# Transposing the second half's normed x, q and k by DMA instead of by matmuls, in a fused decoder layer (sliding-window attention beside a Conformer convolution)

## The chip, the cores and the metric

The kernel runs on the 8 cores of one Trainium2 chip. Each core has a matrix engine (PE, with its weight loads as PEld), a vector engine (DVE), an activation engine (ACT), a general one (POOL) and SP, which only issues DMAs; POOL issues DMAs too. All DMAs of a core share 16 DMA engines. The metric is the device time of the slowest core, in microseconds (us). The sequence of 16384 tokens is cut into 8 pieces of 2048, one per core, each with the 128 tokens before it as a halo; no core waits for another.

## What is computed

The reference, cut to what matters (one layer, d_model 2048):

```python
h = rms_norm(x, pre_norm_g)
p = h @ w_in + b_in
q, k, v, g_attn, glu_val, glu_gate, g_conv = split(p)     # 1024, 128, 128, 1024, 1024, 1024, 1024 columns
q = partial_rope(q.reshape(B, S, 16, 64), cos, sin)
k = partial_rope(k.reshape(B, S, 2, 64), cos, sin)
attn = sliding_window_attention(q, k, v, sinks) * silu(g_attn)      # window 128
conv = conformer_conv(glu_val, glu_gate, ...) * silu(g_conv)
y = concat([attn, conv]) @ w_out + b_out
x = x + rms_norm(y, post_norm_g)
```

## The kernel before

A core's 2048 tokens are worked in two halves of 1024 tokens (`superblock(s)`, s = 0 and 1), each in 8 tiles of 128 tokens, j = 1 to 8. Every matmul contracts over the partitions, so x, once normed, must be transposed: the tile of 128 tokens by 2048 becomes 16 blocks of 128x128 in `XT1`. q and k must be transposed as well before the scores.

A half runs through these stages: the norm of x and its transposition; the products for q (`q_a`, two groups of 512 columns), k and v (`kv_a`); the attention gate (`gateA`, L899); the GLU products of the convolution with the attention units between them (from L944 on); the convolution's gate (L1157); the pointwise product (L1245); the output product (L1276) with the second norm (`o_fin`).

The order on each engine is the order in which the program writes its operations; every engine runs its own list in order. A small dependency tracker (`Ctx`) puts a semaphore wait ahead of an operation where a block of SBUF or a PSUM bank asks for it. DMAs are issued in program order too: SP issues the loads of x and of biases, the stores and shuffles of the convolution and all transposing DMAs, POOL issues weight loads and the stores of the output (they add to what lies in `out`, `accum_op`). In the profile POOL's DMAs are queue q0 and SP's are queue q1.

The stages that the change touches:

- **The second half's norm, inside the first half's output product.** The output product is 32 calls `o_call(j, n)` of 16 matmuls 128x512. After call 3, and then after the calls in `PB` (6, 8, 11, 13, 16, 18, 20, 22), `p1_step(t)` transposes tile t of the second half and norms tile t + 1. `p1_sq` (L527, ACT) sums the squares, `p1_n` (L538, L539, DVE) writes the normed bf16 tile `xn`, of which there is one buffer, and `p1_b` transposes it by 16 matmuls with an identity (L552, PE) into two banks, copied out by ACT (L559) and DVE (L562). x tiles are loaded into three buffers (`p1_load`, L514), the load for tile t + 3 being written behind `p1_a` of tile t + 1. Between these calls `o_fin(j)` norms a finished tile of y (L1294 on ACT, L1300 on DVE) and POOL stores it. Four stores and the weight loads for the second half's q follow each other on POOL's queue at the end of this stage.
- **The second half's q, k and v.** `q_a(0, j)` for 8 tiles (L664), `kv_a(j)` for 8 tiles (L626), `q_a(1, j)` for 8 tiles (L668). Each takes one of 8 PSUM banks in turn; DVE adds the bias (L671, L629), which frees the bank, and applies the rotary embedding (L604 to L615) into a bf16 buffer, of which q has 2 in this half. One tile later PE transposes that buffer, by `q_b` (4 matmuls, L685) or `kv_b` (2 matmuls, L641), and ACT copies it to `MIX` or `kT`.
- **Their loads.** q's bias (`bq1`, 128x1024 f32) is loaded by SP after the last `p1_step`; the bias for k and v (`bkv`, 128x256) after the code of `q_a(0, 8)`. The gate's first weights (`wga[0]`, 2 MB read) are issued by POOL into the buffer that held q's weights, as soon as `q_a(0, 8)` is through.

The first half already transposes its q by DMA: `q_d` (L678) hands SP a transposing DMA of 128x512 from the q buffer to `MIX`, and `att_d` one of 128x1024 for each attention unit.

Of the kernel before, what the change touches and what calls it, by code (L numbers as in the profile page):

```python
# [202 lines left out]
D = 2048  # L203
# [62 lines left out]
def build_program():  # L266
# [17 lines left out]
    with cx:  # L284
# [78 lines left out]
        def nbank():  # L363
            L = rot["list"]
            b = L[rot["i"] % len(L)]
            rot["i"] += 1
            return b
# [24 lines left out]
        s_cp = cx.dsem("cp")  # L392
        s_pw = [cx.dsem("pw%d" % i) for i in range(2)]
# [138 lines left out]
        def p1_n(s, j, n, bufs):  # L532
            xs, xns, gp = bufs
            xb = xs[n % len(xs)]
            xn = xns[n % len(xns)]
            sm = smp[n % 4]
            rsb = sm.ap[:, 1:2]
            cx.op('dve', lambda e: e.reciprocal(out=rsb, in_=rsb), R=[sm], W=[sm])  # L538
            cx.op('dve', lambda e: e.scalar_tensor_tensor(  # L539
                out=xn.ap, in0=xb.ap, scalar=rsb, in1=gp.ap, op0=ALU.mult, op1=ALU.mult),  # L540
                R=[xb, sm, gp], W=[xn])
            return xn
# [5 lines left out]
        def p1_b(s, j, xn):  # L548
            bA, bB = nbank(), nbank()
            for k in range(16):  # L550
                bb = bA if k < 8 else bB
                cx.op('pe', lambda e, k=k, bb=bb: e.transpose(  # L552
                    out=bank_bf[bb][:, (k % 8) * 128:(k % 8 + 1) * 128],
                    in_=xn.ap[:, k * 128:(k + 1) * 128], identity=ident_bf),
                    R=[xn, idn], W=[BK[bb]])
            xv = (XT0 if s == 0 else XT1).ap
            c0 = xcol(s, j)
            extra = xt_t[0] if s == 1 and j == 1 else []
            cx.op('act', lambda e: e.copy(  # L559
                out=xv[:, 0:8, c0:c0 + 128],  # L560
                in_=bank_bf[bA].rearrange("p (k n) -> p k n", n=128)), R=[BK[bA]], W=[xt_t[s][j].a] + extra)
            cx.op('dve', lambda e: e.tensor_copy(  # L562
                out=xv[:, 8:16, c0:c0 + 128],
                in_=bank_bf[bB].rearrange("p (k n) -> p k n", n=128)), R=[BK[bB]], W=[xt_t[s][j].b] + extra)
# [3 lines left out]
        def superblock(s):  # L568
# [12 lines left out]
            NQ = 4 if s == 0 else 2  # L581
# [56 lines left out]
            def kv_b(j, kb):  # L638
                bt = nbank()
                for g in range(2):  # L640
                    cx.op('pe', lambda e, g=g: e.transpose(  # L641
                        out=bank_bf[bt][:, g * 128:(g + 1) * 128], in_=kb.ap[:, g, :, :].rearrange("p a d -> p (a d)"),
                        identity=ident_bf), R=[kb, idn], W=[BK[bt]])
                cx.op('act', lambda e: e.copy(
                    out=kT.ap[:, :, j * 128:(j + 1) * 128],
                    in_=bank_bf[bt][:, 0:256].rearrange("p (g n) -> p g n", n=128)), R=[BK[bt]], W=[kT_t[j]])
# [34 lines left out]

            def q_b(g, j, b_):
                bt = nbank()
                for t in range(4):
                    cx.op('pe', lambda e, t=t: e.transpose(  # L685
                        out=bank_bf[bt][:, t * 128:(t + 1) * 128], in_=b_.ap[:, t * 128:(t + 1) * 128],
                        identity=ident_bf), R=[b_, idn], W=[BK[bt]])
                cx.op('act', lambda e: e.copy(
                    out=MIX.ap[:, 4 * g:4 * g + 4, (j - 1) * 128:j * 128],
                    in_=bank_bf[bt][:, 0:512].rearrange("p (t n) -> p t n", n=128)),  # L690
                    R=[BK[bt]], W=[mix_t[4 * g + t][j - 1] for t in range(4)])

            lag = []

            def later(f, depth=2):
                lag.append(f)
                while len(lag) > depth - 1:
                    lag.pop(0)()

            def drain():  # L700
                while lag:
                    lag.pop(0)()
# [168 lines left out]
            else:  # L871
                wq0, wq1 = nxt["wq"]
                for j in range(1, 9):
                    b_ = q_a(0, j, wq0)
                    later(lambda j=j, b_=b_: q_b(0, j, b_))
# [4 lines left out]
                for j in range(1, 9):  # L880
                    kb = kv_a(j)
                    later(lambda j=j, kb=kb: kv_b(j, kb))
            wga = [wload(w_in, 1280), None]
            for j in range(1, 9):
                b_ = q_a(1, j, wq1)
                if s == 0 and j < 3:
                    play(SEQ_B[j - 1])
                if s == 0:
                    q_d(1, j, b_)
                else:  # L890
                    later(lambda j=j, b_=b_: q_b(1, j, b_))
            wga[1] = wload(w_in, 1792)

            for c in range(8):
                for t2 in range(2):
# [10 lines left out]
                    drain()  # L906
# [442 lines left out]
            def p1_step(t):  # L1349
                if not more or t > 8:  # L1350
                    return
                p1_b(1, t, pend.pop(t))
                if t + 1 < 9:
                    pend[t + 1] = p1_a(1, t + 1, t, bufs)
                if t + 3 < 9:
                    p1_load(1, t + 3, t + 2, bufs)
# [158 lines left out]
```

How the kernel before makes its waits and increments, by code:

```python
            def run(e):  # L170
                for o in ops[eng_name]:
                    waits = o.waits
                    attach = None
                    if eng_name in ('dve', 'pool') and o.fn is not None and o.dma is None and waits:
                        attach = waits[-1]
                        waits = waits[:-1]
                    for d in waits:
                        if d[0] == 'eng':
                            e.wait_ge(esem[d[1]], ops[d[1]][d[2]].rank)
                        else:
                            e.wait_ge(d[1].sem, d[2])
                    if o.fn is None:
                        continue
                    ins = o.fn(e)
                    if attach is not None:
                        if attach[0] == 'eng':
                            ins._wait_ge(esem[attach[1]], ops[attach[1]][attach[2]].rank)
                        else:
                            ins._wait_ge(attach[1].sem, attach[2])
                    if o.dma is not None:
                        ins.then_inc(o.dma.sem, 16)
                    elif o.marked:
                        ins.then_inc(esem[eng_name], 1)
```

## Time and profile before

| what | value |
|---|---|
| median of 3 runs | 1062.01 us (1059.55 to 1062.65) |
| span of the profiled execution, slowest core (core 2) | 1058.9 us |
| spans of all cores | 1049.1 to 1058.9 us |
| PE busy | 1007.3 us (95%) |
| DVE busy | 545.9 us (52%) |
| ACT busy | 402.8 us (38%) |
| POOL busy | 215.1 us (20%) |
| queue q0 (POOL's DMAs) | 80.74 MB, 43.6% of 16 engines' span |
| queue q1 (SP's DMAs) | 74.85 MB, 27.4% of 16 engines' span |

The span runs from the first to the last instruction of the profiled execution; the run's own device time holds the span and a little around it, and the span lies 3.1 us under the median of the runs. Times in the trace are us from the start of the span. The second half's norm lies between 448 and 520, its q, k and v between 551 and 627, its gate from 627 on.

### The profile page before, as it was taken

The page shows a single profiled execution, that of the slowest core. Times are in us where ns is not written, and L with a number is a line of the kernel's source. Part 1 is how long each engine was busy: PE and PEld are TensorE (multiplying, and loading weights), DVE is VectorE, ACT ScalarE, POOL GpSimd, SP SyncE. Part 2 cuts the span into 40 slices and gives each one's busy share as a digit, 9 for nine tenths or more (in the row PEclk, how much of TensorE's full clock was granted, in tenths as well). Part 3 has the DMA queues.
Part 4 walks back from the last instruction along what each step waited for, and adds up shares of the span by engine and source line. Part 5 has one row for each costly group of instructions (what it writes and reads, how often), then busy time and mean ns, then how long its engine had stood idle before and what let it go on. Part 6 is the DMA issues. An engine that isn't in the chain of part 4 may idle for free.

```text
span 1058.9 us, 17240 instructions; the slowest of 8 cores (1049.1 to 1058.9 us)
## 1 busy us (share of the span) xinstructions
PE 1007.3 (95%) x6625; PEld 534.6 (50%) x6682; DVE 545.9 (52%) x921; ACT 402.8 (38%) x999; POOL 215.1 (20%) x216
## 2 busy tenths in 40 slices
PE   4899999898999999999999999989999899999996
PEld 2785445454555444445544644455566544444443
DVE  5475203576767294267545640146777638433334
ACT  4441123564565362045321221255665545302112
POOL 1180000244444400000000000013454450000000
PEclk9999999998999999999999999999999999999999
DMA  8968544598898889978597423376788976983435
GB/s 220 229 151 143 100 80 85 127 192 161 172 211 175 178 185 169 235 176 200 102 145 155 80 41 69 71 171 151 172 195 181 214 171 144 185 163 63 77 71 109
DMA packets 68402, 156.69 MB, mean 148 GB/s; under 512 B 45681, under 2 KB 46065, under 8 KB 57969
## 3 DMA queue, kind: packets, MB, share of 16 engines
q0 software_dynamic: 8928, 80.74, 43.6%
q1 hardware_dynamic: 59394, 74.85, 27.4%
q8 instruction: 54, 0.88, 0.3%
q14 instruction: 26, 0.21, 0.1%
HBM read 188.99 MB, written 36.83 MB: 213 GB/s over the span
## 4 chain that ended last, share of the span: by engine, by line
PE 68%; DVE 13%; ACT 7%; DMA 6%; issue 3%; POOL 2%; SPq 0%; ACTq 0%; DVEq 0%
PE psum L1276 19%; PE psum L899 10%; PE psum L1157 10%; PE psum L1245 5%; PE psum L668 5%; ACT arena L1057 5%; DMA arena<-arena 4%; PE psum L944 3%; PE psum L954 3%; DMA arena<-x_ext 2%; DVE arena L1044 2%; DVE psum L1036 2%; PE psum L664 2%; PE psum L651 2%; DVE arena L1082 2%
## 5 line engine op out<-in xcount | busy, mean ns | idle before, releaser
L1276 PE MATMUL psum<-arena 128*128 128x512 bf16 x939 | 207.2, 379 | 1.1
L1276 PEld LDWEIGHTS psum<-arena 128*128 128x128 bf16 x960 | 93.6, 98 | 111.4
L944 PE MATMUL psum<-arena 128*128 128x352 bf16 (+1 forms) x768 | 125.6, 318 | 0.0
L954 PE MATMUL psum<-arena 128*128 128x352 bf16 (+1 forms) x768 | 120.7, 310 | 0.0
L1057 ACT ACTIVATE arena<-psum,arena 128x128 f32<-128x128 f32 x256 | 94.0, 367 | 55.4 <-DVE arena L1047 37.3
L1157 PE MATMUL psum<-arena 128*128 128x512 bf16 x498 | 110.1, 379 | 1.2 <-issue 0.5
L899 PE MATMUL psum<-arena 128*128 128x512 bf16 x502 | 110.5, 379 | 0.5
L944 PEld LDWEIGHTS psum<-arena 128*128 128x128 bf16 x768 | 74.2, 100 | 44.6 <-issue 7.1
L1036 DVE COPY_PREDICATED psum<-arena,psum 128x1024 f32<-128x1024 uint16 x32 | 38.7, 1210 | 109.6 <-PE psum L1030 109.6
L954 PEld LDWEIGHTS psum<-arena 128*128 128x128 bf16 x768 | 75.1, 98 | 37.7
L1294 ACT ACTIVATE arena<-arena 128x2048 bf16<-128x2048 f32 x15 | 28.6, 1909 | 152.2 <-DVE arena L1279 152.2
L1071 POOL TENSOR_TENSOR arena<-arena 128x1024 bf16<-128x1024 f32 x32 | 60.5, 1890 | 119.4 <-DVE arena L1070 119.4
L1157 PEld LDWEIGHTS psum<-arena 128*128 128x128 bf16 x512 | 49.8, 98 | 61.4 <-issue 2.4
L1279 DVE TENSOR_TENSOR arena<-psum,arena 128x512 f32<-128x512 f32 x60 | 41.3, 689 | 76.2 <-PE psum L1276 66.8
L899 PEld LDWEIGHTS psum<-arena 128*128 128x128 bf16 x512 | 50.0, 98 | 59.9
L962 DVE SCALAR_TENSOR_TENSOR arena<-arena 128x352 bf16<-128x352 f32 (+1 forms) x48 | 24.9, 520 | 101.0 <-ACT arena L957 101.0
L152 POOL DMA_DIRECT2D arena<-w_in x33 | 18.6, 570 | 230.0 <-PE psum L899 108.8
L998 PE MATMUL psum<-arena 128*32 128x512 bf16 x1024 | 58.4, 379 | 0.0
L668 PE MATMUL psum<-arena 128*128 128x512 bf16 x249 | 56.2, 379 | 1.4 <-ACT arena L828 0.8
L1245 PE MATMUL psum<-arena 128*128 128x512 bf16 x252 | 55.4, 379 | 0.2
L947 ACT ACTIVATE arena<-psum,arena 128x352 f32<-128x352 f32 (+1 forms) x48 | 26.1, 545 | 76.5 <-PE psum L944 74.3
L527 ACT ACTIVATE arena<-arena 128x2048 bf16<-128x2048 f32 x17 | 32.5, 1912 | 57.8 <-DMA arena<-x_ext 57.8
(143 smaller groups left out, 1265.8 us busy)
## 6 DMA issues: line engine op xcount, KB each, us to landing
arena<-w_in POOLq DMA_DIRECT2D x12, 2048.0 KB, 15.8
arena<-x_ext SPq DMA_DIRECT2D x18, 1024.0 KB, 12.2
arena<-w_in POOLq DMA_DIRECT2D x15, 1024.0 KB, 10.3
out<-arena POOLq DMA_DIRECT2D x15, 1024.0 KB, 8.2
arena<-w_out POOLq DMA_DIRECT2D x6, 2048.0 KB, 19.7
scr<-arena SPq DMA_DIRECT2D x16, 264.0 KB, 3.0
arena<-scr SPq DMA_DIRECT2D x16, 264.0 KB, 4.1
arena<-scr SPq DMA_DIRECT2D x16, 263.8 KB, 5.6
```

The costliest lines, as they stand in the source:

```text
L668: cx.op('pe', lambda e, k=k: e.matmul(out=bank[b], lhsT=xv[:, k, c0:c0 + 128], rhs=wq.ap[:, k, :], start=(k == 0), stop=(k == 15)), R=[wq, ...
L899: cx.op('pe', lambda e, k=k, b=b, c0=c0, c=c: e.matmul(out=bank[b], lhsT=wga[c // 4].ap[:, k, (c % 4) * 128:(c % 4 + 1) * 128], rhs=xv[:, ...
L944: cx.op('pe', lambda e, k=k: e.matmul(out=bank[bv][:, 0:n], lhsT=wbuf.ap[:, k, o:o + 128], rhs=xv[:, k, st:st + n], start=(k == 0), stop=( ...
L954: cx.op('pe', lambda e, k=k: e.matmul(out=bank[bg][:, 0:n], lhsT=wbuf.ap[:, k, o + 128:o + 256], rhs=xv[:, k, st:st + n], start=(k == 0), ...
L998: cx.op('pe', lambda e, m=m, g=g, o=o: e.matmul(out=bank[by][32 * g:32 * (g + 1), :], lhsT=dg.ap[:, m, g, :], rhs=rs.ap[:, g, o:o + 512], ...
L1036: cx.op('dve', lambda e: e.copy_predicated(out=SV[:, :, 0, :], mask=msel_u.unsqueeze(1).broadcast_to([128, 8, 128]), data=SV[:, :, 1, :]), ...
L1057: cx.op('act', lambda e, h=h: e.activation(out=eu.ap[:, h, :], in_=SV[:, h, 0, :], func=AF.Exp, scale=0.125, bias=st["nm"].ap[:, h:h + 1], ...
L1071: cx.op('pool', lambda e: e.tensor_tensor(out=pu.ap, in0=eu.ap, in1=st["rden"].ap.unsqueeze(2).broadcast_to([128, 8, 128]), op=ALU.mult), ...
L1157: cx.op('pe', lambda e, k=k, b=b, c0=c0: e.matmul(out=bank[b], lhsT=wgc[c // 4].ap[:, k, (c % 4) * 128:(c % 4 + 1) * 128], rhs=xv[:, k, c0 ...
L1245: cx.op('pe', lambda e, k=k, b=b, t2=t2, c2=c2: e.matmul(out=bank[b], lhsT=wpw[c2 // 4].ap[:, k, (c2 % 4) * 128:(c2 % 4 + 1) * 128], rhs=z ...
L1276: cx.op('pe', lambda e, k=k: e.matmul(out=bank[b], lhsT=MIX.ap[:, k, j * 128:(j + 1) * 128], rhs=wo[n][k][0].ap[:, wo[n][k][1], :], start= ...
L1279: cx.op('dve', lambda e: e.tensor_tensor(out=y.ap[:, n * 512:(n + 1) * 512], in0=bank[b], in1=bout.ap[:, n * 512:(n + 1) * 512], op=ALU.ad ...
```

## The change

In the second half the three transpositions leave PE. `p1_b`, `kv_b` and `q_b` go; `p1_d`, `kv_d` and the existing `q_d` take their places, each one transposing DMA issued by SP from SBUF to SBUF. The normed tile is written over the start of its own x buffer, so that three of them exist and no buffer is needed beside them; a load of x into that buffer now waits until the DMA has read it. The q buffers become 4 in this half as well. The one-tile delay (`later`) goes.

```diff
         def p1_n(s, j, n, bufs):
...
-            xn = xns[n % len(xns)]
+            xn = xns[n % len(xns)] if s == 0 else mk(xb.off, [D], BF16)
...
-        def p1_b(s, j, xn):
-            bA, bB = nbank(), nbank()
-            for k in range(16):
-                bb = bA if k < 8 else bB
-                cx.op('pe', lambda e, k=k, bb=bb: e.transpose(
...
+        def p1_d(j, n, xn):
+            c0 = xcol(1, j)
+            cx.dma('sp', XT1.ap[:, :, c0:c0 + 128], xn.ap, s_xt[n % 3], R=[xn],
+                   W=[xt_t[1][j]] + (xt_t[0] if j == 1 else []), transpose=True)
...
-            NQ = 4 if s == 0 else 2
+            NQ = 4
...
-            def kv_b(j, kb):
...
+            def kv_d(j, kb):
+                cx.dma('sp', kT.ap[:, :, j * 128:(j + 1) * 128], kb.ap.rearrange("p g a d -> p (g a d)"),
+                       s_kt[(cnt["kv"] - 1) % 3], R=[kb], W=[kT_t[j]], transpose=True)
...
-            def q_b(g, j, b_):
...
                 for j in range(1, 9):
                     b_ = q_a(0, j, wq0)
-                    later(lambda j=j, b_=b_: q_b(0, j, b_))
+                    q_d(0, j, b_)
                 cx.dma('sp', bkv.ap, bqkv_d[:, 1024:1280], s_bkv, W=[bkv])
...
                 for j in range(1, 9):
                     kb = kv_a(j)
-                    later(lambda j=j, kb=kb: kv_b(j, kb))
+                    kv_d(j, kb)
...
-                if s == 0:
-                    q_d(1, j, b_)
-                else:
-                    later(lambda j=j, b_=b_: q_b(1, j, b_))
+                q_d(1, j, b_)
...
-                p1_b(1, t, pend.pop(t))
+                p1_d(t, t - 1, pend.pop(t))
                 if t + 1 < 9:
                     pend[t + 1] = p1_a(1, t + 1, t, bufs)
```

On SP, in the stage of the second half's norm (x_ext are the tiles of x, bqkv_bc 128x1024 is q's bias, the 128x16x128 rows are `p1_d`), the difference reads:

```order
-L152 DMA arena<-x_ext 128x2048 x8
+L152 DMA arena<-x_ext 128x2048 x3
+L152 DMA_TRANSPOSE arena<-arena 128x16x128
+L152 DMA arena<-x_ext 128x2048
...
+L152 DMA_TRANSPOSE arena<-arena 128x16x128 x3
 L152 DMA arena<-bqkv_bc 128x1024
```

Five loads of x now stand each behind a transposing DMA, and q's bias stands behind all eight.

On SP, just behind that, in the stage of q, k and v, the list of the change reads (128x4x128 is `q_d`, 128x2x128 is `kv_d`, bqkv_bc 128x256 is `bkv`):

```order
L152 DMA arena<-bqkv_bc 128x1024
L152 DMA_TRANSPOSE arena<-arena 128x4x128 x8
L152 DMA arena<-bqkv_bc 128x256
L152 DMA_TRANSPOSE arena<-arena 128x2x128 x8
L152 DMA_TRANSPOSE arena<-arena 128x4x128 x8
```

Before, the two loads of biases stood here alone, one behind the other; now `bkv` is behind the eight `q_d` of the first group of q.

On PE, the kernel before at the end of the output product and the start of q (L552 are the 16 transposing matmuls of a tile of x, L685 the 4 of a tile of q):

```order
L552 MATMUL psum<-arena 128x128 x16
L1276 MATMUL psum<-arena 128x512 x32
L552 MATMUL psum<-arena 128x128 x16
L1276 MATMUL psum<-arena 128x512 x144
L664 MATMUL psum<-arena 128x512 x32
L685 MATMUL psum<-arena 128x128 x4
L664 MATMUL psum<-arena 128x512 x16
```

and the same stretch of the change, with the lines as they are numbered there (L1233 is the output product, L647 and L651 the two groups of q, L615 is k and v):

```order
L1233 MATMUL psum<-arena 128x512 x512
L647 MATMUL psum<-arena 128x512 x128
L615 MATMUL psum<-arena 128x256 x128
L651 MATMUL psum<-arena 128x512 x128
```

No transposing matmul is left between them.

## Rows read from the trace of the kernel before

**Rows 1.** The page, chain that ended last: shares of the span by engine.

```profile
PE 68%; DVE 13%; ACT 7%; DMA 6%; issue 3%; POOL 2%; SPq 0%; ACTq 0%; DVEq 0%
```

**Rows 2.** Timeline, PE: start, length, engine, line, operation, count, idle before and releaser.

```profile
457.31 1.06 PE L552 MATMUL psum<-arena 128*128 128x128 bf16 x16
...
559.38 0.38 PE L685 MATMUL psum<-arena 128*128 128x128 bf16 x4 [1.25 <-DVE arena L615]
559.60 3.62 PE L664 MATMUL psum<-arena 128*128 128x512 bf16 x16
...
577.98 3.62 PE L664 MATMUL psum<-arena 128*128 128x512 bf16 x16
...
586.15 0.28 PE L641 MATMUL psum<-arena 128*128 128x128 bf16 x2
586.26 1.91 PE L626 MATMUL psum<-arena 128*128 128x256 bf16 x16
...
598.38 3.40 PE L668 MATMUL psum<-arena 128*128 128x512 bf16 x15
...
627.46 3.62 PE L899 MATMUL psum<-arena 128*128 128x512 bf16 x16
```

**Rows 3.** Waits of PE, 550 to 720: total us, times, longest.

```profile
PE psum L685 <- DVE arena L615: 1.9, 2, 1.3
```

**Rows 4.** DMA, 107.9 to 111: packets, MB, share; then issues, us to landing.

```profile
q1 hardware_dynamic: 544, 0.13, 20.7%
...
arena<-arena SPq DMA_TRANSPOSE x1, 2.4
```

**Rows 5.** DMA, 71 to 75 (two rows) and 114 to 132 (the third).

```profile
q0 software_dynamic: 32, 0.52, 91.5%
q1 hardware_dynamic: 32, 0.01, 1.5%
...
arena<-arena SPq DMA_TRANSPOSE x1, 15.0
```

**Rows 6.** Windows: busy of five engines, granted clock, DMA share, GB/s.

```profile
505.50:517.00 11.50, 11.45 (x66) 5.68 (x66) 7.31 (x9) 6.75 (x10) 0.86 (x1) 1.00 0.01 1
517.00:577.00 60.00, 58.48 (x296) 27.40 (x297) 29.21 (x55) 10.56 (x15) 4.86 (x7) 1.00 1.00 169
577.00:583.00 6.00, 6.00 (x42) 3.51 (x40) 3.29 (x10) 1.48 (x3) 0.54 (x1) 1.00 0.01 1
```

**Rows 7.** DMA, 517 to 577: POOL's queue; then an issue of SP.

```profile
q0 software_dynamic: 1147, 9.44, 95.2%
...
arena<-bqkv_bc SPq DMA_DIRECT2D x1, 512.0 KB, 6.7
```

**Rows 8.** Timeline, DVE and POOL, 512 to 583.

```profile
515.89 0.86 POOL L152 DMA_DIRECT2D out<-arena  x1 [16.51 <-DVE arena L1300]
...
516.59 2.35 DVE L539 SCALAR_TENSOR_TENSOR arena<-arena 128x2048 bf16<-128x2048 f32 x1
...
557.10 0.69 DVE L671 TENSOR_TENSOR arena<-psum,arena 128x512 f32<-128x512 f32 x1
...
559.15 0.68 DVE L671 TENSOR_TENSOR arena<-psum,arena 128x512 f32<-128x512 f32 x1
...
582.18 0.54 POOL L152 DMA_DIRECT2D arena<-w_in  x1 [12.99 <-PE psum L685]
```

**Rows 9.** DMA issues: 577 to 583; the page; 445 to 465.

```profile
arena<-w_in POOLq DMA_DIRECT2D x1, 2048.0 KB, 14.6
...
scr<-arena SPq DMA_DIRECT2D x16, 264.0 KB, 3.0
...
arena<-x_ext SPq DMA_DIRECT2D x2, 1024.0 KB, 7.1
```

**Rows 10.** Windows around a short idle stretch of PE, columns as in Rows 6.

```profile
699.00:703.50 4.50, 1.22 (x10) 0.48 (x10) 2.03 (x5) 3.54 (x16) 1.14 (x1) 1.00 0.30 58
703.50:707.00 3.50, 3.50 (x14) 1.87 (x13) 2.75 (x4) 0.00 (x0) 1.90 (x1) 0.52 0.54 167
```

More of the change, by code:

```diff
@@ L392, in build_program @@
         s_cp = cx.dsem("cp")
+        s_xt = [cx.dsem("xt%d" % i) for i in range(3)]
+        s_kt = [cx.dsem("kt%d" % i) for i in range(3)]
         s_pw = [cx.dsem("pw%d" % i) for i in range(2)]
@@ L546, in p1_a @@
             return p1_n(s, j, n, bufs)
-        def p1_b(s, j, xn):
-            bA, bB = nbank(), nbank()
-            for k in range(16):
-                bb = bA if k < 8 else bB
-                cx.op('pe', lambda e, k=k, bb=bb: e.transpose(
[L553 to L564, printed above, removed]
+        def p1_d(j, n, xn):
+            c0 = xcol(1, j)
+            cx.dma('sp', XT1.ap[:, :, c0:c0 + 128], xn.ap, s_xt[n % 3], R=[xn],
+                   W=[xt_t[1][j]] + (xt_t[0] if j == 1 else []), transpose=True)
         out_t = [T("out%d" % i) for i in range(NSUP * NJ)]
@@ L636, in kv_a @@
                 return kb
-            def kv_b(j, kb):
[L639 to L646, printed above, removed]
+            def kv_d(j, kb):
+                cx.dma('sp', kT.ap[:, :, j * 128:(j + 1) * 128], kb.ap.rearrange("p g a d -> p (g a d)"),
+                       s_kt[(cnt["kv"] - 1) % 3], R=[kb], W=[kT_t[j]], transpose=True)
             def q_h(b, j, wp, h):
@@ L680, in q_d @@
                        W=[mix_t[4 * g + t][j - 1] for t in range(4)], transpose=True)
-            def q_b(g, j, b_):
[L683 to L702, printed above, removed]
             rot["list"] = list(range(8))
@@ L905, in superblock @@
                         bias=cp[:, C_BGA + c:C_BGA + c + 1]), R=[BK[b], cpa], W=[gateA[c]])
-                    drain()
                 if c == 3:
```

## The prediction

> **What bounds the kernel now.** I read the page first: the chain that ended last is 68% PE [rows 1], so matmuls taken off PE shorten the kernel wherever nothing else is late. Then I read PE's timeline in the two stages that change [rows 2]: the reader is to see matmuls without a gap, with the transposing ones (L552, L685, L641) standing in line between the products. Last I read the DMA views, because the work moves there. Two things are to be seen. A transposing DMA is quick on idle DMA engines [rows 4] and very slow beside a weight load [rows 5]. And from 517 to 577, just where the last tiles of x and the first of q must be transposed, the DMA engines have no free time: share 1.00, against 0.01 before and after [rows 6], and nearly all of it is POOL's queue, 1147 packets [rows 7]: one store of output, q's weights, three more stores, the weights for k and v.
>
> **What the change removes.** On PE, a tile of x costs 1.06, and 8 of them 8.5 [rows 2]. A tile of q costs 0.22 (559.60 less 559.38), and 16 of them 3.5. A tile of k costs 0.11 (586.26 less 586.15), and 8 of them 0.9. Two waits of PE for DVE at L685 go too, 1.9 [rows 3]. Together 14.8. The copies out of PSUM on ACT and DVE go as well; neither engine bounds these stages, so I count nothing for them. Writing the normed tile over its own buffer is the same DVE instruction at another address: nothing.
>
> **What it adds: the cost of one transposing DMA.** A q tile alone moves 544 packets in 20.7% of a 3.1 us window, so 0.64, and lands 2.4 after its issue [rows 4]. A tile of x has four times the blocks, 128 packets for each of the 16 DMA engines: some 2.6 of moving, landing after about 4.4 (estimate: 2.4 plus three more times 0.64). On free engines all of it would hide. Beside a weight load it does not: from 71 to 75 POOL's queue moved 32 packets and SP's queue also 32 [rows 5], that is, the engines took one small packet of the transposition for each large one of the load; and a q tile issued just ahead of a load landed after 15.0 instead of 2.4 [rows 5]. The Trainium skill ("DMA: Bandwidth & Descriptors", Queues, rings and completion order) says that an engine drains a whole packet, typically 9 to 17 descriptors, before it turns to another queue; if that were so of a transposition's 256-byte pieces it would lose little beside a load. The rows show one piece per turn; what the page's way would give is the first rival.
>
> **Where that bites first: tile 8 of x and q's bias.** DVE's list has the last scaling of `o_fin(4)` ahead of the norm of tile 8: the store goes out at 515.89, the norm starts at 516.59 [rows 8]. So the transposition of tile 8 comes behind that store, and POOL's queue is never empty again until 577. In those 60 us it moves 1147 packets, 72 for each engine [rows 7], and with one piece per turn at most 72 of tile 8's 128 get through. The rest waits for 577. Does that end move? It is 60 us of back-to-back transfers that begin with the store. PE would reach the store's product up to 8.5 earlier, so 568.5 is the early bound. Against that, five loads of x now wait, each, for a transposition to leave their buffer, and that one for the stores in its way; a load takes 7.1 [rows 9] and each round now some 4.4 more. I take 577 as it is now, nearer to the store's row than to the bound, and 581 as the late bound.
>
> Then the pieces left (at least 56 of 128 for each engine, at 34 in 0.64) take 1.1, and with the landing tile 8 is there at about 579.5. q's bias stands behind it on the same queue: before, it landed 6.7 after its issue in a stretch with traffic [rows 7]; on engines just freed I take 2.5, so 582. If tile 7 is caught as well, both are 3 later.
>
> PE runs ahead meanwhile: it starts q at 551.2 less 8.5, does seven tiles, and stands still until 579.5. `q_a(0, 8)` then ends at 583.0, where it ended at 581.4 (577.98 and 3.46). The whole gain of the norm stage is gone here.
>
> **Where it bites again: DVE.** DVE can add q's bias only from 582 on, where it began at 557.10, and needs 2.05 a tile (559.15 less 557.10) [rows 8]. The gate's weights go out 0.7 after `q_a(0, 8)`, as now (582.18), so at 583.7, and land 14.6 later, at 598.3 [rows 8, 9]. In that time the first `q_d` are starved once more, the first being issued only at about 584. There are 4 q buffers: tiles 1 to 4 are done at 590.2, tile 5 stops ahead of writing its buffer until `q_d` of tile 1 has landed, about 599. The rest of tile 5 takes 0.8 and three more tiles 6.2: 606.0. Only then is `q_d` of tile 8 issued, and `bkv` is behind it: 1.2 for the issue (estimate, half of the quiet landing of 2.4) and 3.0 for the landing, which is what 264 KB from the same queue takes [rows 9], so 610.2. The first addition for k and v takes 0.4 and frees the bank that the second group of q needs: 610.6, against 598.38 now [rows 2].
>
> From there eight tiles of q took 29.1 to the gate (627.46 less 598.38), of which 1.7 were transpositions: 27.4, so the gate starts at 638.0 instead of 627.46, and one more q transposition of 0.2 goes behind it: 10.3 later.
>
> **The clock.** After 4.5 us in which PE worked 1.2, the next 3.5 us ran at a granted clock of 0.52, that is at 1.2 GHz instead of 2.4 [rows 10]; that is worth 1.7. PE will stand still for longer than that twice, before `q_a(0, 8)` and before the second group of q. Bounds 0 and 3.4; I take 1.7, one such stretch on the path.
>
> Sum: 10.3 and 1.7 make 12.0 more. The profiled span lies 3.1 under the median of the runs; the difference belongs to both kernels, so I add to the median: 1062.0 + 12.0 = **1074.0**. After the gate I change nothing: k and q of the second half have 50 us of gate products to land in.
>
> Bounds of this case: POOL's queue drained 8.5 earlier, no clock loss, and the first `q_d` through ahead of the weights (2.05): 1061.8. Drained 4 later, tile 7 caught too (3), a second clock stretch (1.7): 1083.
>
> **Rivals.**
> - *Transposing DMAs get through beside the loads.* In larger groups per turn, all tiles would land between stores and the biases would be in time; every step hides and 14.8 is won: 1047.2. This is what the skill's "Advanced Engine Details and Errata" (X-Bar Transpose) would lead to as well, which calls transposing DMAs as fast as ordinary ones. For it: 2.4 on quiet engines. Against it: the 32 and 32 packets and the 15.0. Chance 0.13.
> - *Starved once, but not twice.* Tile 8 and q's bias are late as above, but `q_d` lands in time for the buffers, since the first ones slip in ahead of the gate's weights. Then DVE works eight tiles without a stop, 582 + 16.4 = 598.4; `bkv` lands 4.2 later; the second group starts at 603.0 and the gate at 630.4: 2.7 later, one 0.2 won back, so about 1064.5, and 1056 if the queue is drained 8.5 earlier. Against it: weights and the first `q_d` are issued within half a microsecond of each other. Chance 0.15.
> - *The loads of x become the bound.* A load waits for a transposition, that for a store, and the next transposition stands behind the load; if five rounds pile up, ACT and DVE wait for x, stores and weights go out later, and the drained queue moves to 587: 1084. It decides when a round of load and transposition exceeds the 9 us or so that a tile has (8 tiles in 70 us). Chance 0.10.
>
> My forecast has 0.62.
>
> **How the numbers follow.** About 0.3%, 3.2 us, is what a measurement here can tell from no change. Faster: the first rival and the early end of the second, 0.13 + 0.03 = 0.16. Same: the middle of the second, 0.10. Slower: the forecast, the third rival and the late end of the second, 0.74. The range leaves out the first rival and half of the third: from 1059, under the forecast's low bound and the second rival's middle, to 1084.
>
> **What would show it.** Right: SP's transposing DMA of tile 8 landing some 55 us or more after its issue; an idle stretch of PE ahead of the eighth `q_a(0, j)`; DVE waiting at the first L654 (the bias addition of the change) for bqkv_bc until about 582; DVE then stopped at L595 for a transposing DMA until the gate's weights have landed; PE's second group of q starting near 610. Wrong: more SP packets than POOL packets in a stretch where both queues are full; PE without a gap from 551 to 627; or the first of these stops without the second, which is the second rival.

## The result and the profile after

The change is slower: a median of 1100.9 us against 1060.79 for the kernel before on the same chips, ratio 1.0385, 95% interval 1.0345 to 1.0426. Executions in which one die's cores ran at a lower granted clock are left out of this and of every median and ratio below. The forecast was 1074.0 with a range up to 1084: right in direction, but 12.0 of loss where about 40 came. The profiled execution took 1107.56 with a span of 1106.0 on core 2; the other cores' spans lie between 1068.9 and 1082.6. In the other executions core 0 or core 6 was the slowest (1095.3 to 1101.9), and the fastest core of each needed 1059.3 to 1064.7. So even the fastest core is 10 to 16 above the fastest of before (1049.1), and which core loses most changes from run to run; the metric takes the worst of eight.

The chain that ended last, from the page of the change, in answer to [rows 1]:

```profile
PE 49%; DMA 20%; DVE 13%; ACT 7%; SPq 5%; issue 3%; POOL 3%; ACTq 0%; DVEq 0%; POOLq 0%
```

PE fell from 68% to 49%, DMA rose from 6% to 20%, and SP's own sequencer is on the chain: transfers now set much more of the end than before. Where they do, PE's timeline on core 2 says (start, length, count, idle before), in answer to [rows 2]:

```profile
544.57 24.33 PE L647 MATMUL psum<-arena 128*128 128x512 bf16 x112
603.94 5.24 PE L647 MATMUL psum<-arena 128*128 128x512 bf16 x16 [35.03 <-DMA arena<-arena]
609.02 10.64 PE L615 MATMUL psum<-arena 128*128 128x256 bf16 x96
635.00 5.10 PE L615 MATMUL psum<-arena 128*128 128x256 bf16 x32 [15.33 <-DVE arena L654]
643.24 27.57 PE L651 MATMUL psum<-arena 128*128 128x512 bf16 x125 [3.15 <-DVE arena L594]
670.65 29.52 PE L857 MATMUL psum<-arena 128*128 128x512 bf16 x133
```

The places are the forecast ones: no transposing matmul in line, seven tiles of q at once, a stop before the eighth, a late second group (L651), a late gate (L857). A second stop, among the products for k and v (15.33 before 635.00), was not forecast. The sizes are not the forecast ones either: 603.94 for 579.5, 643.24 for 610.6, 670.65 for 638.0. The gate starts 43.2 later than before [rows 2]; 3.9 more are lost behind it, 2.8 of them in the attention units' waits for DVE (4.1 before, 6.9 now).

DVE in the same stretch, in answer to [rows 8]: it waits for q's bias, then for a q buffer, then for the bias for k and v.

```profile
605.18 0.69 DVE L654 TENSOR_TENSOR arena<-psum,arena 128x512 f32<-128x512 f32 x1 [53.17 <-DMA arena<-bqkv_bc]
...
633.37 0.23 DVE L595 TENSOR_TENSOR arena<-arena 128x64 bf16<-128x64 f32 x1 [16.69 <-DMA arena<-arena]
...
642.35 0.42 DVE L618 TENSOR_TENSOR arena<-psum,arena 128x256 f32<-128x256 f32 x1 [3.77 <-DMA arena<-bqkv_bc]
```

The DMA issues, 570 to 606 (three rows) and 606 to 636 (the fourth): KB and us to landing, in answer to [rows 4, 5, 9].

```profile
arena<-w_in POOLq DMA_DIRECT2D x1, 1024.0 KB, 31.4
arena<-bqkv_bc SPq DMA_DIRECT2D x1, 512.0 KB, 30.7
arena<-arena SPq DMA_TRANSPOSE x1, 79.5
...
arena<-w_in POOLq DMA_DIRECT2D x1, 2048.0 KB, 23.8
```

Tile 8's transposition took 79.5 from issue to landing, the weights for k and v 31.4, q's bias 30.7, the gate's weights 23.8 instead of 14.6. Transfers of 1 to 2 MB got slow as well, not only the small pieces. The windows (columns as in [rows 6]) show when:

```profile
529.00:550.00 21.00, 20.84 (x97) 9.32 (x97) 11.90 (x16) 6.62 (x9) 1.77 (x2) 1.00 1.07 158
550.00:573.00 23.00, 18.90 (x88) 8.38 (x86) 2.01 (x1) 0.00 (x0) 1.42 (x2) 1.00 0.96 168
573.00:604.00 31.00, 0.06 (x1) 0.10 (x2) 0.00 (x0) 0.12 (x1) 0.00 (x0) 0.50 1.12 71
604.00:610.00 6.00, 6.00 (x26) 2.74 (x26) 4.51 (x14) 0.28 (x1) 0.24 (x1) 0.73 0.20 55
610.00:621.00 11.00, 9.66 (x89) 8.42 (x86) 6.19 (x20) 0.00 (x0) 0.30 (x1) 1.00 1.25 46
```

Up to 573 the DMA engines moved 158 to 168 GB/s, as before [rows 6]. From 573 to 604 they were as busy (1.12) and moved 71, and from 610 to 621, as the gate's load began, 46. The share says "full", the GB/s say that little gets through. I call such a stretch a crawl below. The forecast lacked it.

What waits, the packets of one core show. On core 4, whose crawl is the shortest, 551 to 555 (the last store still running; first two rows) and 558 to 565 (last two): packets, MB, share of 16 engines.

```profile
q0 software_dynamic: 106, 0.82, 98.8%
q1 hardware_dynamic: 104, 0.03, 5.1%
...
q1 hardware_dynamic: 134, 0.03, 124.8%
q0 software_dynamic: 8, 0.06, 6.2%
```

In the first stretch one transposing piece goes for each packet of the store, and a piece takes 31 ns (5.1% of 16 x 4 us over 104). In the second POOL's queue holds 6.2%, the time of one engine of sixteen, and a piece takes 1.04 us on average (124.8% of 16 x 7 us over 134): over thirty times as long. The single packets of the trace say more. The store's last packets end near 557.4; from 558.04 on the large packets are those of the load for k and v, issued at 553.84. They come one at a time (at 558.04, 560.18, 561.28, 562.48, 563.12, 563.75 and 564.38), and with each of them 13 to 21 pieces start within 0.3 us and stay open about as long as it does, 0.62 to 2.13 us. At 566 thirteen packets of the load itself stay open for 6.5 us. On core 2, in the second stop, fifteen packets of the gate's load stay open from about 611.3 to 624.5, while a sixteenth engine takes a piece (31 ns) and a packet (1.23 us) in turn. So the engines with an open piece or packet move little else meanwhile. It looks as if a transposition needs its pieces from all engines in step, so that one engine that still has large packets in turn holds the others, and the packets of the load behind them too.

### The profile page after: what moved, and what is told of

It is laid out like the page before. It is cut to its first block, busy times and chain, and to the rows that moved or that the text cites. A ratio compares the mean times of both kernels' runs of the same rounds, so it can differ in the third digit from the quotient of the medians.

```text
span 1106.0 us, 16850 instructions; the slowest of 8 cores (1068.9 to 1106.0 us)
## 1 busy us (share of the span) xinstructions
PE 1000.5 (90%) x6420; PEld 525.6 (48%) x6474; DVE 542.3 (49%) x913; ACT 384.2 (35%) x967; POOL 217.4 (20%) x216
## 4 chain that ended last, share of the span: by engine, by line
PE 49%; DMA 20%; DVE 13%; ACT 7%; SPq 5%; issue 3%; POOL 3%; ACTq 0%; DVEq 0%; POOLq 0%
PE psum L857 10%; PE psum L1114 10%; DMA arena<-arena 9%; PE psum L1233 9%; DMA arena<-x_ext 5%; PE psum L651 5%; SPq L152 5%; ACT arena L1014 4%; PE psum L901 3%; DMA arena<-bqkv_bc 3%; PE psum L911 3%; PE psum L1202 2%; DMA arena<-w_out 2%; DVE arena L1001 2%; DVE psum L993 2%
## 5 line engine op out<-in xcount | busy, mean ns | idle before, releaser
L1233 PE MATMUL psum<-arena 128*128 128x512 bf16 x941 | 206.5, 379 | 1.0
L1233 PEld LDWEIGHTS psum<-arena 128*128 128x128 bf16 x960 | 94.0, 98 | 113.2
L1114 PE MATMUL psum<-arena 128*128 128x512 bf16 x498 | 110.1, 379 | 1.2 <-issue 0.5
L857 PE MATMUL psum<-arena 128*128 128x512 bf16 x502 | 110.3, 379 | 0.5
L1251 ACT ACTIVATE arena<-arena 128x2048 bf16<-128x2048 f32 x15 | 28.7, 1910 | 149.9 <-DVE arena L1236 145.8
L857 PEld LDWEIGHTS psum<-arena 128*128 128x128 bf16 x512 | 50.1, 98 | 60.4
L647 PE MATMUL psum<-arena 128*128 128x512 bf16 x128 | 29.6, 394 | 35.1 <-DMA arena<-arena 35.0
L651 PE MATMUL psum<-arena 128*128 128x512 bf16 x250 | 55.2, 379 | 4.2 <-DVE arena L594 3.1
L1039 DVE TENSOR_TENSOR arena<-arena 128x1024 bf16<-128x1024 bf16 x64 | 52.6, 822 | 9.3 <-DMA arena<-arena 8.2
```

The source lines that it names most:

```text
L651: cx.op('pe', lambda e, k=k: e.matmul(out=bank[b], lhsT=xv[:, k, c0:c0 + 128], rhs=wq.ap[:, k, :], start=(k == 0), stop=(k == 15)), R=[wq, ...
L857: cx.op('pe', lambda e, k=k, b=b, c0=c0, c=c: e.matmul(out=bank[b], lhsT=wga[c // 4].ap[:, k, (c % 4) * 128:(c % 4 + 1) * 128], rhs=xv[:, ...
L1039: cx.op('dve', lambda e, o_=o_, m=m: e.tensor_tensor(out=o_.ap, in0=pc.ap, in1=m.unsqueeze(1).broadcast_to([128, 8, 128]), op=ALU.mult), R ...
L1114: cx.op('pe', lambda e, k=k, b=b, c0=c0: e.matmul(out=bank[b], lhsT=wgc[c // 4].ap[:, k, (c % 4) * 128:(c % 4 + 1) * 128], rhs=xv[:, k, c0 ...
L1233: cx.op('pe', lambda e, k=k: e.matmul(out=bank[b], lhsT=MIX.ap[:, k, j * 128:(j + 1) * 128], rhs=wo[n][k][0].ap[:, wo[n][k][1], :], start= ...
```

## The experiments

All of them use plain copies. Every transposing DMA is replaced by an ordinary one on the same queue, at the same place, between the same buffers. The stand-ins leave the transposition out, so these kernels do not compute the layer; only their times are of use. For x, q and k the pieces are the same, 256 bytes each; those of the attention weights became 2 KB each, in every kernel here, so that this does not enter where two of them are compared. This separates what small pieces and the queue's order do from what transposing itself does. No further kernel with transposing DMAs was run.

**The stand-in, in both kernels.** For x (those of q, k and the attention weights become plain copies too):

```diff
-            cx.dma('sp', XT1.ap[:, :, c0:c0 + 128], xn.ap, s_xt[n % 3], R=[xn],
-                   W=[xt_t[1][j]] + (xt_t[0] if j == 1 else []), transpose=True)
+            cx.dma('sp', XT1.ap[:, :, c0:c0 + 128], xn.ap.rearrange("p (k n) -> p k n", n=128), s_xt[n % 3], R=[xn],
+                   W=[xt_t[1][j]] + (xt_t[0] if j == 1 else []))
```

> The kernel before with each of its 48 transposing DMAs (q of the first half, the attention weights) replaced by a plain DMA that copies the same 256-byte pieces between the same buffers without transposing them, so scores and weighted values are computed on blocks that are not transposed. Base line for the next run. Both theories: within 6 us of the kernel before (1055 to 1066), since none of these DMAs is on the path that sets the end, and none of them is in the stage where the change acts.

> The change with all 80 transposing DMAs replaced by plain copies of the same 256-byte pieces (2048 for a tile of x, 512 for one of q, 256 for one of k) between the same buffers, at the same places of the same queue; the blocks of x, q, k and the attention weights are not transposed. Theory PIECES: what starves is any stream of small pieces beside POOL's large packets, one piece per turn, and SP's queue in its order. Then tile 8 of x lands 50 us or more after its issue, the first addition of q's bias waits for it, and the run is 20 to 45 us slower than copy_before. Theory TRANSPOSE: the turn-taking and the crawl belong to the transposing DMA. Then plain pieces pass beside the stores and loads, tile 8 lands within 15 us, the removed matmuls count in full, and the run is 8 to 15 us faster than copy_before. Theory LOADS: each load of x now waits for a DMA to leave its buffer, whatever the kind; 10 to 20 us slower with tile 8's copy itself landing in time.

Measured: copy_before 1058.76, ratio to before 0.9991 (0.9978 to 1.0005): the stand-in itself makes no difference that shows. copy_after 1067.9, ratio 1.0083 (1.0063 to 1.0103): about 9 us slower than copy_before, and far from the change's 1.0385. That is what PIECES says in its signs but not in its size (20 to 45), and not TRANSPOSE (faster); LOADS, which had tile 8's copy in time, is refuted. PE and DVE in copy_after, core 4:

```profile
542.35 24.34 PE L647 MATMUL psum<-arena 128*128 128x512 bf16 x112
577.37 5.28 PE L647 MATMUL psum<-arena 128*128 128x512 bf16 x16 [10.68 <-DMA arena<-arena]
...
606.02 27.79 PE L651 MATMUL psum<-arena 128*128 128x512 bf16 x128 [1.86 <-DVE arena L618]
633.64 55.42 PE L857 MATMUL psum<-arena 128*128 128x512 bf16 x256
```

```profile
578.47 0.69 DVE L654 TENSOR_TENSOR arena<-psum,arena 128x512 f32<-128x512 f32 x1 [30.18 <-DMA arena<-bqkv_bc]
...
598.96 0.23 DVE L595 TENSOR_TENSOR arena<-arena 128x64 bf16<-128x64 f32 x1 [6.89 <-DMA arena<-arena]
```

This is the forecast, step by step: tile 8 at 577.37 (579.5 forecast), q's bias at 578.47 (582), DVE's stop ending at 598.96 (599, though it holds the seventh tile and not the fifth), the second group at 606.02 (610.6), the gate at 633.64 (638.0). Only a stop of 5.71 among the products for k and v was not in it. And its packets, 530 to 560 (first two rows) and 567 to 578 (last two):

```profile
q0 software_dynamic: 505, 4.68, 98.7%
q1 hardware_dynamic: 503, 0.13, 3.1%
...
q0 software_dynamic: 213, 1.48, 69.0%
q1 hardware_dynamic: 1377, 0.83, 26.1%
```

One piece for each large packet here as well, 505 and 503: the turn-taking is that of any small piece. But once the stores end, 1377 packets, q's bias among them, go in 11 us at 33 ns each on average beside the load (26.1% of 16 x 11 us over 1377), and that load, of the weights for k and v, lands after 11.2 instead of 31.4. There is no crawl. The same holds on all cores, counted packet by packet from 440 to 660: of the 26624 plain 256-byte pieces of copy_after none stays open over 0.3 us on seven cores, and two on core 6 (the longest 0.45 us); of the change's pieces 264 to 420 do on each core (the longest 5.4 us). So starvation and the queue's order are worth some 9 us; the rest of the loss, 1.0385 against 1.0083, some 32 us, comes with transposing.

**Half of the change each.** From here on each edit is shown against copy_after. copy_x_only takes q and k back to matmuls (`q_d(1, ...)` and `kv_d` like the line shown):

```diff
-                    q_d(0, j, b_)
+                    later(lambda j=j, b_=b_: q_b(0, j, b_))
```

copy_qk_only takes x back (XPE holds all eight tiles):

```diff
-                p1_d(t, t - 1, pend.pop(t))
+                if t in XPE:
+                    p1_b(1, t, pend.pop(t))
+                else:
+                    p1_d(t, t - 1, pend.pop(t))
```

> copy_after with q and k of the second half transposed by matmuls, as before; only x goes by copies. QUEUE: tile 8 and q's bias are as late (577 and 578.5), but no pieces of q stand ahead of the bias for k and v; DVE does its eight tiles by 595, the second group of q starts near 596.5 and takes 29.1 to the gate: 626, so 1059 to 1063. TILE8: the gate as in copy_after plus the 1.7 of q's matmuls, 1068 to 1071.

> copy_after with x transposed by matmuls; only q and k go by copies. Tile 8 and q's bias are as early as before; the first copies of q starve until POOL's queue is empty, near 577, so DVE stops at the fifth tile for want of a buffer until then and ends the eighth near 585; the bias for k and v lands near 588; the second group starts near 597, the gate near 625 instead of 627.5. QUEUE and TILE8 both: 1053 to 1060. If instead the q buffers cost more than that (the stop lasts until the gate's weights have landed), 1062 to 1068.

Measured: copy_x_only 1085.07 (two executions, 1084.49 and 1085.64), ratio 1.0210 (1.0171 to 1.0249), a miss: slower than both parts together. copy_qk_only 1059.90, ratio 0.9973 (0.9957 to 0.9988), at the upper end of what was expected. PE in copy_x_only:

```profile
583.93 0.58 PE L678 MATMUL psum<-arena 128*128 128x128 bf16 x4 [34.51 <-DVE arena L604]
```

With q transposed on PE, the first `q_b` stands in PE's list behind the second product and waits for q's bias, so PE gets two tiles done instead of seven. Moving q to DMA took away a wait that moving x had made; the two halves do not add up.

**Tile 8 alone, and the bias.** copy_tile8_pe is the last edit with one tile:

```diff
+        XPE = (8,)
```

copy_bias_first loads both biases right after tile 1, and sends the squares' junk to `MIX`:

```diff
-                    if t == 8:
+                    if t == 1:
                         cx.dma('sp', bq1.ap, bqkv_d[:, 0:1024], s_bqkv, W=[bq1])
+                        bkv1 = mk(O_CV + 16896, [256], F32)
+                        cx.dma('sp', bkv1.ap, bqkv_d[:, 1024:1280], s_bkv, W=[bkv1])
```

> copy_after with tile 8 of x alone transposed by matmuls; tiles 1 to 7 by copies. Nothing of x is left in SP's queue when POOL's queue fills, so q's bias lands some 10 us after its issue and PE stands still only for the weights of k and v. TILE8 and QUEUE both: the gate near 621 instead of 634, 1050 to 1058, faster than copy_before by up to 8. If tile 7 is starved in tile 8's place, the loss stays: 1062 to 1070.

> copy_after with both biases of the second half loaded right after tile 1 of x (the squares' junk output goes to columns of MIX that are used up, to make room). Theory QUEUE: of the 9 us that copy_after loses, the larger part is the biases' place in SP's queue behind starved pieces. Tile 8 still lands near 577, but DVE has added the bias to seven tiles by then; k and v follow q at once; the second group of q starts near 597 instead of 606, the gate near 625 instead of 634: 1057 to 1062, as copy_before. Theory TILE8: what costs is PE's standstill before the eighth tile alone; then no change, 1065 to 1070.

Measured: copy_tile8_pe 1060.87, ratio 0.9981 (0.9968 to 0.9994): the loss of copy_after is gone, but hardly any of the gain appears. Its PE timeline says why:

```profile
520.68 1.86 PE L559 MATMUL psum<-arena 128*128 128x128 bf16 x16 [8.73 <-DVE arena L541]
...
600.57 30.20 PE L670 MATMUL psum<-arena 128*128 128x512 bf16 x128 [4.78 <-DVE arena L637]
```

PE waits 8.73 for tile 8's norm, because tile 8's x comes late (its load is issued at 509.2; in copy_before the last load of x is out by 491.9), and 4.78 for the bias for k and v behind q's copies. The 7.4 us of seven tiles go there.

copy_bias_first: 1065.59, ratio 1.0046 (1.0021 to 1.0070). It was flawed twice: the biases stand ahead of four loads of x and delay them, and the second one lies over columns of `b_out` still in use. copy_bias_mid mends the first by loading them at `t == 5`; copy_bias_order mends both, with q's bias alone at `t == 5` and the other ahead of q's copies:

```diff
                 wq0, wq1 = nxt["wq"]
+                cx.dma('sp', bkv.ap, bqkv_d[:, 1024:1280], s_bkv, W=[bkv])
```

> copy_bias_first once more with the biases behind the last load of x instead of ahead of four of them: both go out right after tile 5's copy and tile 8's load, so the chain of x loads is as in copy_after (470 to 508 us) and only the biases' place behind tiles 6 to 8 in SP's queue is undone. QUEUE: tile 8 near 577 as in copy_after, DVE has added q's bias to seven tiles by then, second group near 597 instead of 606, gate near 625 instead of 634: 1057 to 1062. TILE8 (PE's standstill alone costs): no change, 1065 to 1070.

> copy_bias_mid without its flaw: there the bias for k and v went over columns of b_out that were still in use, so DVE's additions of the output waited for it. Here q's bias goes out right after tile 5's copy and tile 8's load, and the bias for k and v ahead of q's copies, where its buffer is free. QUEUE: tile 8 near 577 as in copy_after; DVE adds q's bias to four tiles, stops at the fifth for want of a buffer until the copies of q get through near 578, and ends the eighth by 586; the second group starts near 597 instead of 606: 1057 to 1062. TILE8 (PE's standstill before the eighth tile costs by itself, whatever stands behind it): 1064 to 1070.

Measured: copy_bias_mid 1067.17, ratio 1.0050 (1.0032 to 1.0068), with DVE held 15.75 at an output addition by the misplaced bias. copy_bias_order has only two executions that can be compared, 1063.15 (the profiled one) and 1060.14, beside 1061.99 for the kernel before, and so no interval. Its stages can be read nevertheless, here on core 6, its slowest:

```profile
584.77 6.51 PE L651 MATMUL psum<-arena 128*128 128x512 bf16 x16 [15.01 <-DMA arena<-arena]
591.12 14.14 PE L619 MATMUL psum<-arena 128*128 128x256 bf16 x128
605.09 27.79 PE L655 MATMUL psum<-arena 128*128 128x512 bf16 x128
```

From the eighth tile to the second group are 20.3, in copy_after 28.7 (606.02 less 577.37): the biases' place is worth 8.3 (8.2 to 9.8 when each core is set against itself in copy_after), as QUEUE had it. Tile 8 itself came 7.4 later on this core, but that does not eat up the gain: each core's gate starts 2.5 to 10.0 earlier than the same core's in copy_after (632.72 for 635.20 on core 6, 626.92 for 634.45 on core 2). That is about where copy_before has it (627.39 on core 2), though core 6 is still 4.5 behind (628.25 there). So most of the 9 us of copy_after seem to come from the biases' place; two executions cannot show more. Across the runs tile 8 follows the fourth store (`o_fin(4)`) at a nearly fixed distance: 60.8 in copy_after (516.59), 62.0 in copy_bias_order (522.81), 61.6 in copy_bias_mid (527.58), 64.6 in copy_bias_first (527.86). What delayed that store delayed tile 8.

**The buffer, and all cures at once.** copy_own_buf undoes the overwriting:

```diff
-            xn = xns[n % len(xns)] if s == 0 else mk(xb.off, [D], BF16)
+            xn = xns[n % len(xns)]
```

copy_all_cures adds `XPE = (8,)` to it, and the load of `bkv1` right behind that of `bq1`.

> copy_after with the normed tile in a buffer of its own, as in the kernel before, instead of over its own x (the squares' junk output moves to MIX). A load of x then waits for the norm and no longer for the copy out of the buffer, so the five loads are issued at 456 to 492 as before, not 459 to 508. LOADS: the lateness of the x loads is a cause of the loss; tile 8 is normed 10 us earlier, before the store, and lands by 530: 1050 to 1058. STARVED: DVE's list holds the scaling of o_fin(4) ahead of tile 8's norm, so tile 8's copy stays behind the store and lands near 577; no change, 1064 to 1070.

> copy_after with every cause removed that the runs name: the normed tile in its own buffer, tile 8 of x by matmuls, the bias for k and v loaded right behind q's. What is left of the gain of the removed matmuls then shows: PE starts q near 544, ends its eight tiles near 572, waits for the weights for k and v (landing 578 to 581), the second group starts near 595, the gate near 622 instead of 628: 1050 to 1056. If DVE's stop at the q buffers is worth more, the gate near 628 and 1058 to 1062: then the transfers give back all that the matmuls cost, whatever the order.

Measured: copy_own_buf 1077.76, ratio 1.0147 (1.0125 to 1.0168): neither theory. Its x loads do go out earlier (the last by 502 instead of 507.6), but there is one buffer for normed tiles, and now the norm of tile 8 waits for the copy of tile 7, and q's bias, which shares that buffer, for the copy of tile 8:

```profile
515.46 2.35 DVE L545 SCALAR_TENSOR_TENSOR arena<-arena 128x2048 bf16<-128x2048 f32 x1 [7.70 <-DMA arena<-arena]
...
590.41 0.69 DVE L658 TENSOR_TENSOR arena<-psum,arena 128x512 f32<-128x512 f32 x1 [36.18 <-DMA arena<-bqkv_bc]
```

So writing the tile over its own x is the better half of a bad choice. copy_all_cures: 1060.16, ratio 0.9982 (0.9968 to 0.9995), but it has that buffer and the misplaced bias as well (PE waits 15.53 for tile 8's norm) and tells little.

**The ceiling, and a mixture.** drop_xq has neither matmuls nor DMAs for x and q of the second half (the calls of `q_d` there go too):

```diff
-                p1_d(t, t - 1, pend.pop(t))
+                pend.pop(t)
```

copy_some_pe has tiles 1, 2 and 8 by matmuls, and `bkv` as in copy_bias_order:

```diff
+        XPE = (1, 2, 8)
```

> copy_before without the transposition of the second half's x and q at all: no matmul, no copy out of PSUM and no DMA in its place; products work on what lies in the buffers, k stays on PE. The ceiling of the change: 13.9 us of PE (8.5, 3.5 and 1.9) if nothing else is late, 1043 to 1048; if the load of the weights for k and v or DVE's bias additions become the bound, 1049 to 1055.

> copy_after with tiles 1, 2 and 8 of x by matmuls, 3 to 7 by copies, and the bias for k and v ahead of q's copies. The loads of tiles 4 and 5 then wait for the norm alone, so tile 8's load should be some 5 us late instead of 16, within the 10 us by which its norm was already behind DVE's list. PE loses 3.2 of the 8.5; no copy of x stands in SP's queue when POOL's fills. If LOADS and the biases' order are all that is left of the loss: the gate near 621, 1051 to 1055, near the ceiling that drop_xq showed (1052.1). If the weights for k and v or the q buffers hold PE as well: 1056 to 1061, no gain.

Measured: drop_xq 1052.03, ratio 0.9898 (0.9871 to 0.9925), some 10 of the 13.9 that PE sheds. Its gate starts at 617.12, 11.1 ahead of copy_before (628.25), since PE waits 3.01 for the weights for k and v:

```profile
541.45 27.79 PE L648 MATMUL psum<-arena 128*128 128x512 bf16 x128
572.25 5.32 PE L610 MATMUL psum<-arena 128*128 128x256 bf16 x32 [3.01 <-DMA arena<-w_in]
...
617.12 3.62 PE L880 MATMUL psum<-arena 128*128 128x512 bf16 x16
```

copy_some_pe: 1055.73, ratio 0.9940 (0.9922 to 0.9958), somewhat over half of that:

```profile
518.99 1.75 PE L559 MATMUL psum<-arena 128*128 128x128 bf16 x16 [4.87 <-DVE arena L541]
...
594.48 27.79 PE L670 MATMUL psum<-arena 128*128 128x512 bf16 x128
622.11 55.42 PE L876 MATMUL psum<-arena 128*128 128x512 bf16 x256
```

With tiles 1, 2 and 8 on PE and the bias for k and v ahead, plain pieces do save time, though the last load of x still goes out as late as in copy_after (507.79 and 507.63). Whether transposing DMAs would in this arrangement was not tried.

## Why the prediction was wrong

**The gain.** "Together 14.8" was right as PE's work and too large as time: without any replacement for x and q 10 of 13.9 show.

**Tile 8 starved behind POOL's queue.** Right in place, cause and, for plain pieces, in size: the queue is full for some 61 us from the fourth store on, one piece goes for each packet, and copy_after has tile 8 at 577.37.

**The step that failed** is "Then the pieces left ... take 1.1, and with the landing tile 8 is there at about 579.5", and the same assumption in "land 14.6 later, at 598.3". I took a transposing piece to cost a turn, and the engines to be free once the stores were through. In the change the engines crawl at 71 GB/s from 573 to 604, and tile 8 lands at 604. The same program with plain copies of the same pieces does what I forecast. The slowest core loses 26.6 there (603.94 on core 2, 577.37 on core 4 of copy_after), and 10.7 more between the eighth tile and the second group (39.3 against 28.7), where the gate's load crawled too; from there to the gate the two take 27.4 and 27.6. Core by core tile 8 comes 9.0 to 27.8 later than in copy_after on seven cores, and on core 4, with the short crawl, 1.7 earlier; the gate starts 4.2 to 36.2 later on all eight. ("About 4.4" for the landing of a tile of x should be 4.3; nothing hangs on it.)

[Rows 5] could not have told me the size. There a piece took 30 ns (1.5% of 16 x 4 us over 32) with all engines in the load alike. I carried that over to the end of a run of stores, where one engine is behind the others, without a row for such a stretch, and I counted pieces where I should also have asked how long one can stay open. The trace of before does hold a row of the kind, which I overlooked: core 2, 314.3 to 316, where a transposition of the first half meets packets of POOL's queue.

```profile
q1 hardware_dynamic: 426, 0.11, 116.1%
q0 software_dynamic: 15, 0.04, 12.8%
```

Here a piece takes 74 ns on average (116.1% of 16 x 1.7 us over 426), and 23 of them stay open over 0.5 us, up to 1.5 us. Over the whole trace 360 to 510 pieces on each core stay open over 0.3 us; in copy_before no 256-byte piece does. These stretches last a microsecond or two, so they would not have given the 30 us, but they show that a transposing piece is not always over in 30 ns. The forecast treated a transposing DMA as a stream of small packets.

**The biases behind it on SP's queue.** Right: 8.3 by copy_bias_order against copy_after. **DVE's stop at the buffers** was right in kind; in the change it hit the sixth tile instead of the fifth, and ended at 633.37. That copy_after ended it at 598.96, as forecast for 599, is in part luck, since it was the seventh tile there. The stop among the products for k and v, which follows from it, was not seen: their banks come free by DVE's additions.

**The clock.** I charged one stretch (1.7) of a possible two (3.4). Both came, though the second behind a stop that was not forecast: the eighth tile took 5.24 instead of 3.46 after 35 us of standing, and the two `kv_a` after the second stop 5.10 instead of 3.5. The granted clock was 0.50 from 573 to 604, that is 1.2 GHz.

**The rivals.** "Transposing DMAs get through beside the loads" is refuted, for plain pieces too (505 and 503). So is "Starved once, but not twice": DVE waited 16.69 for a q buffer in the change and 6.89 in copy_after. Where the Trainium skill ("DMA: Bandwidth & Descriptors", Queues, rings and completion order) has a queue keep an engine for a packet of several descriptors, these rows show one 256-byte piece per turn. "The loads of x become the bound" was half true: the fourth store came at 521.55 instead of 515.89 [rows 8], and copy_tile8_pe shows 8.73 of waiting for tile 8's norm; it was not the bound of the change, since the crawl covered it.

What starts the crawl is open. It comes on all eight cores, 2.0 to 3.4 us after POOL issues the load for k and v, with transposing pieces still waiting; a second one, at 610, hit core 2 alone, though the others also issued their gate's weights beside waiting `q_d`s. That the crawl comes with transposing is shown by its absence in copy_after. That engines must advance together is an inference from the packets of the change, and no run varied it; nor did any run with transposing DMAs have the load at another time, so "the load starts it" is no more than what coincides. The Trainium skill ("Advanced Engine Details and Errata", X-Bar Transpose (TRN2)) speaks of "16-row wavefronts" of a transposition, which fits sixteen engines moving in step; that one row comes from each engine is my inference. The same section calls transposing DMAs as fast as regular ones; beside the stores and the load here they were not, with tile 8 ready at 603.94 against 577.37 for plain copies of the same pieces. Most of the 79.5 from issue to landing is not the transposition's own, since the plain copy of tile 8 waits behind the stores as well.

## What to carry to other kernels

In this kernel a transposing DMA was cheap where its DMA engines were otherwise idle (2.4 to landing for a tile of q, [rows 4]) and dear beside a run of stores with a load behind it. Three things follow. Let it be over before the next large transfer starts, which no run tried. Keep the last tile ahead of a long run of stores on PE: with plain copies that took away the loss (copy_tile8_pe, 1060.87 for 1067.9). Keep nothing that another engine waits for behind it on the same queue: with plain copies that was worth 8.3 (copy_bias_order). Read the DMA share together with GB/s: here a full share at under half the rate (71 and 46 against 168) meant engines that wait, not engines that work. When the price of an operation under contention is not in the trace, a stand-in that moves the same pieces without the special function tells which part is the queue and which the function.

## What was not expected of the hardware

- A 256-byte piece of a transposition, 31 ns long beside stores, took 1.04 us on average while one engine of sixteen still worked through large packets (core 4, 558 to 565); the load of 1 MB beside the crawl took 31.4 on core 2, where the same load beside plain copies took 11.2 (copy_after, core 4).
- An issue can itself last long on SP while earlier pieces of its queue still wait: three transposing DMAs took it 61.60 to issue in the change, and q's bias 48.56 in copy_after, where the issue of a load of x takes 0.33. What SP would issue next waits as well. That the queue is full then is my inference.

```profile
512.81 61.60 SPq L152 DMA_TRANSPOSE arena<-arena  x3
```

```profile
519.77 48.56 SPq L152 DMA_DIRECT2D arena<-bqkv_bc  x1
```
